# TensorE's loops over FFN units written out, and the attention's weighing, scores and weight splits put in another order, in a float32 decoder trunk on one core

### Which function is being tuned?

```python
def conv_ffn(h, w_up, w_conv, b_conv, w_down):
    g, u = jnp.split(h @ w_up, 2, axis=-1)
    g = causal_dwconv(g, w_conv) + b_conv
    return (jax.nn.silu(g) * u) @ w_down

x = x + short_conv_mixer(rmsnorm(x, norm_mix[0]), a_w_in[0], a_conv[0], a_w_out[0])
x = x + conv_ffn(rmsnorm(x, norm_ffn[0]), ...)
k, v = jnp.split(rmsnorm(x, kv_norm) @ w_kv, 2, axis=-1)      # 8 heads of 128
q = rmsnorm(x, norm_mix[1]) @ b_w_q[0]
s = q @ k.T * 128 ** -0.5 - slope[h] * (pos_q - pos_k)        # causal, per head
o = softmax(s) @ v
x = x + o @ b_w_o[0]
x = x + conv_ffn(rmsnorm(x, norm_ffn[1]), ...)
return rmsnorm(x, final_norm)
```

### What does the change do?

- TensorE's `Fori` over units 3 to 10 is replaced by straight code for the same units; the loops of the other engines stay.
- `head_bank`: heads 0 to 5 alternate by pair between `acc[0]` and `acc[1]` (before: always `acc[1]`; heads 6 and 7 keep `pair[0]`). The scores of heads 4 and 5 wait for `mix_lo` of heads 0 and 1; the other scores have no wait on `mix_lo` any more.
- TensorE weighs the previous pair of heads after the whole K projection, not after its first half, and in the last step after the scores of heads 6 and 7. The output projection takes its token tile 1 first, then tile 0.
- ScalarE and VectorE take the K sum and split ahead of `heads_mixed` and softmax; at the end of the attention `hi_ahead(2)`, `lo_ahead(2)` and `hi(O0 + 2)` change places, and VectorE's `row_max` goes ahead of `heads_mixed`.
- ScalarE splits the third slot of the two FFN openings and of the V stage before the second pair of `h_hi` of the boundary, not after. In the V stage both engines take `v(0, 0)` ahead of the split of slot `V0 + 3`.

```diff
--- before.py
+++ after.py
@@ -249,7 +249,7 @@
 
         def head_bank(h):
 
-            return pair[0][:, h % 2, :] if h >= NH - 2 else acc[1][h % 2][:]
+            return pair[0][:, h % 2, :] if h >= NH - 2 else acc[h // 2 % 2][h % 2][:]
 
         block = ctx.enter_context(nc.Block())
 
@@ -399,6 +399,7 @@
                 for h in range(2):
                     square(r + 1, 1, h)
                 if n < 5:
+                    hi((FFN[0], V0, FFN[1])[r] + 2)
                     for h in range(2):
                         h_hi(n, 1, h)
                     load_gain(n + 1)
@@ -450,7 +451,6 @@
 
             def ffn(l):
                 s, U = FFN[l], l * UNITS
-                hi(s + 2)
                 copy_opening(s, 0, l + 1, 2 if l == 0 else 5)
                 hi(s + 3)
                 copy_opening(s, 1, l + 1, None)
@@ -554,9 +554,8 @@
             boundary(1, 2)
 
 
-            hi(V0 + 2)
+            v(0, 0)
             hi(V0 + 3)
-            v(0, 0)
             v(0, 1)
             hi(KQ0)
             v(1, 0)
@@ -586,23 +585,23 @@
                     act.activation(mix_hi[:, 2 * p + e, :], head_bank(2 * p + e)[:, 0:256], ACT.Copy).then_inc(mix_hi_ready, 1)
 
             for p in range(NH // 2 - 1):
+                kq_copy(2 * p + 2)
+                kq(2 * p + 2)
                 if p:
                     heads_mixed(p - 1)
-                kq_copy(2 * p + 2)
                 exp(2 * p)
                 exp(2 * p + 1)
                 hi(KQ0 + 2 * p + 5)
-                kq(2 * p + 2)
                 kq_copy(2 * p + 3)
                 kq(2 * p + 3)
                 heads_probs(p)
                 if p < NH // 2 - 2:
                     hi(KQ0 + 2 * p + 6)
-            hi_ahead(2)
+            hi(O0 + 2)
             heads_mixed(NH // 2 - 2)
             exp(NH - 2)
             exp(NH - 1)
-            hi(O0 + 2)
+            hi_ahead(2)
             heads_probs(NH // 2 - 1)
             hi(O0 + 3)
             heads_mixed(NH // 2 - 1)
@@ -898,27 +897,27 @@
                                       mix_hi[:, 2 * p + e, :].bitcast(F32), ALU.subtract).then_inc(mix_lo_ready, 1)
 
             for p in range(NH // 2 - 1):
+                kq_whole(2 * p + 2)
+                kq(2 * p + 2)
                 if p:
                     heads_mixed(p - 1)
-                kq_whole(2 * p + 2)
                 row_max(2 * p)
                 row_max(2 * p + 1)
                 normal_probs(2 * p)
                 normal_probs(2 * p + 1)
                 lo(KQ0 + 2 * p + 5)
-                kq(2 * p + 2)
                 kq_whole(2 * p + 3)
                 kq(2 * p + 3)
                 heads_probs(p)
                 if p < NH // 2 - 2:
                     lo(KQ0 + 2 * p + 6)
-            lo_ahead(2)
-            heads_mixed(NH // 2 - 2)
             row_max(NH - 2)
             row_max(NH - 1)
+            heads_mixed(NH // 2 - 2)
             normal_probs(NH - 2)
             normal_probs(NH - 1)
             lo(O0 + 2)
+            lo_ahead(2)
             heads_probs(NH // 2 - 1)
             lo(O0 + 3)
             heads_mixed(NH // 2 - 1)
@@ -1100,10 +1099,9 @@
                 gate_up(l, 2)
                 pe.wait_ge(squared, step4(2 * l + 1, 1, 1))
                 down(l, 2)
-                with pe.Fori(0, TURNS) as turn:
-                    for j in range(3, 3 + LOOPED):
-                        gate_up(l, j, turn)
-                        down(l, j, turn)
+                for j in range(3, UNITS):
+                    gate_up(l, j)
+                    down(l, j)
                 j = UNITS - 2
                 U = l * UNITS + j
                 finish(FFN[l] + 3 * UNITS - 2, act_pair(j), (act_lo_ready, U + 1), act_pair(j + 1), (act_lo_ready, U + 2), next_n)
@@ -1180,8 +1178,8 @@
                 e, par = h % 2, h // 2 % 2
                 dst = head_bank(h)
                 pe.wait_ge(kq_lo_ready, 2 * (h // 2) + 2)
-                if h >= 2:
-                    pe.wait_ge(mix_lo_ready, KD // 2 + h - 1)
+                if NH - 4 <= h < NH - 2:
+                    pe.wait_ge(mix_lo_ready, KD // 2 + h - 3)
                 K = (kq_hi[:, par, 0, 256 * e:256 * e + 256], kq_lo[:, par, 0, 256 * e:256 * e + 256])
                 Q = (kq_hi[:, par, 1, 256 * e:256 * e + 256], kq_lo[:, par, 1, 256 * e:256 * e + 256])
                 split_matmul(dst[:, 0:P], ([q[:, 0:P] for q in Q], [k[:, 0:P] for k in K]), True, True)
@@ -1208,11 +1206,12 @@
                 sK, sQ = KQ0 + 2 * p + 2, KQ0 + 2 * p + 3
                 wait_slot(sK)
                 pe.wait_ge(kq_sum, 2 * p + 1)
-                project(sK, 0, hA, 0)
+                for e in range(2):
+                    last = project(sK, 0, hA, e)
+                last.then_inc(slot_done, 1)
                 if p:
                     weigh(2 * p - 2)
                     weigh(2 * p - 1)
-                project(sK, 0, hA, 1).then_inc(slot_done, 1)
                 scores(2 * p)
                 scores(2 * p + 1)
                 pe.wait_ge(kq_sum, 2 * p + 2)
@@ -1227,20 +1226,19 @@
 
             p = NH // 2 - 1
             wait_slot(O0)
-            pe.wait_ge(mix_lo_ready, KD // 2 + 2)
-            out_rows_of(0, 0)
+            pe.wait_ge(mix_lo_ready, KD // 2 + 4)
+            out_rows_of(0, 1)
+            scores(2 * p)
+            scores(2 * p + 1)
             weigh(2 * p - 2)
             weigh(2 * p - 1)
-            scores(2 * p)
-            scores(2 * p + 1)
             wait_slot(O0 + 1)
-            pe.wait_ge(mix_lo_ready, KD // 2 + 4)
-            out_rows_of(1, 0)
+            out_rows_of(1, 1)
             pe.wait_ge(mix_lo_ready, KD // 2 + 6)
-            out_rows_of(0, 1).then_inc(slot_done, 1)
+            out_rows_of(0, 0).then_inc(slot_done, 1)
             transpose_probs(2 * p)
             transpose_probs(2 * p + 1)
-            out_rows_of(1, 1).then_inc(slot_done, 1)
+            out_rows_of(1, 0).then_inc(slot_done, 1)
             weigh(2 * p)
             weigh(2 * p + 1)
             finish(O0 + 2, mix_pair(2), (mix_lo_ready, KD // 2 + 6), mix_pair(3), (mix_lo_ready, KD // 2 + 8), 4)
```

### Where does the old version spend its time?

One profiled execution on the slowest core, in us unless ns is written; L12 is line 12 of the kernel. 1 busy time (PEld: TensorE's weight loads), 2 busy tenths in 40 slices (PEclk: granted clock), 3 DMA queues, 4 the chain that ended last, 5 costly groups with the idle time before them and its releaser, 6 DMA issues.

```text
span 602.9 us, 8168 instructions
## 1 busy us (share of the span) xinstructions
PE 585.9 (97%) x3119; PEld 501.0 (83%) x3119; DVE 421.4 (70%) x508; ACT 314.7 (52%) x380; POOL 10.1 (2%) x22
## 2 busy tenths in 40 slices
PE   8999999999999999999999898799999999999995
PEld 6988888888888888888878787588888888888884
DVE  4687976677766666668767777677676666666664
ACT  6543563575554544555536646545675445544541
POOL 2000000000000000000100000000000000000000
PEclk9999999999999999999999989799999999999998
DMA  9986558446556655564566324253666545655001
GB/s 294 347 273 214 205 175 278 155 160 204 185 180 201 210 185 172 200 209 145 170 209 244 141 70 141 71 177 137 209 210 210 189 169 202 208 166 183 0 0 70
DMA packets 80911, 107.99 MB, mean 179 GB/s; under 512 B 1833, under 2 KB 71665, under 8 KB 80882
## 3 DMA queue, kind: packets, MB, share of 16 engines
q1 hardware_dynamic: 80160, 104.97, 52.5%
q10 hardware_dynamic: 722, 2.63, 1.2%
HBM read 106.54 MB, written 1.05 MB: 178 GB/s over the span
## 4 chain that ended last, share of the span: by engine, by line
PE 91%; DVE 5%; ACT 3%; issue 1%; POOL 0%; DVEq 0%; ACTq 0%; POOLq 0%
PE pair L951 34%; PE pair L952 17%; PE acc L993 8%; PE acc L995 8%; PE acc L997 8%; PE pair L935 3%; PE pair L937 3%; PE pair L936 3%; PE pair L1007 2%; DVE wgt L620 2%; PE acc L935 1%; PE acc L937 1%; PE acc L936 1%; ACT wgt L359 1%; PE acc L1116 1%
## 5 line engine op out<-in xcount | busy, mean ns | idle before, releaser
L951 PE MATMUL pair<-hA,wgt 128*128 128x512 f32 x864 | 306.0, 399 | 0.0
L620 DVE TENSOR_TENSOR wgt<-raw,wgt 128x2048 fp32r<-128x2048 f32 x94 | 215.0, 2291 | 63.7 <-ACT wgt L359 63.6
L952 PE MATMUL pair<-hA,wgt 128*128 128x256 f32 x864 | 242.1, 280 | 0.0
L951 PEld LDWEIGHTS pair<-hA,wgt 128*128 128x128 f32 x864 | 163.0, 189 | 38.8
L359 ACT ACTIVATE wgt<-raw 128x2048 fp32r<-128x2048 f32 x94 | 179.4, 1912 | 26.2 <-PE acc L997 22.8
L952 PEld LDWEIGHTS pair<-hA,wgt 128*128 128x128 f32 x864 | 163.6, 189 | 0.6
L993 PE MATMUL acc<-wgt,kq_hi 128*128 128x512 f32 x160 | 49.8, 393 | 0.0
L995 PE MATMUL acc<-wgt,kq_hi 128*128 128x512 f32 x160 | 49.7, 392 | 0.0
L997 PE MATMUL acc<-wgt,kq_lo 128*128 128x512 f32 x160 | 49.3, 390 | 0.0
L426 ACT ACTIVATE scratch<-scratch 128x512 f32<-128x512 f32 x22 | 13.9, 632 | 59.7 <-DVE scratch L698 59.7
L440 ACT ACTIVATE scratch<-pair 128x512 f32<-128x512 f32 x20 | 11.9, 595 | 59.9 <-PE pair L952 59.9
(11 more groups left out here) (143 smaller groups left out, 613.3 us busy)
## 6 DMA issues: line engine op xcount, KB each, us to landing
raw<-in_ffn_w_up SPq DMA_DIRECT2D x44, 1024.0 KB, 5.1
raw<-in_ffn_w_down SPq DMA_DIRECT2D x22, 1024.0 KB, 4.8
raw<-in_a_w_in SPq DMA_DIRECT2D x11, 1024.0 KB, 10.6
raw<-in_w_kv SPq DMA_DIRECT2D x8, 1024.0 KB, 5.2
raw<-in_a_w_out SPq DMA_DIRECT2D x4, 1024.0 KB, 5.0
raw<-in_b_w_q SPq DMA_DIRECT2D x4, 1024.0 KB, 5.5
raw<-in_b_w_o SPq DMA_DIRECT2D x4, 1024.0 KB, 5.2
raw<-in_a_w_in SPq DMA_DIRECT2D x2, 512.0 KB, 6.4
```

What stands on the lines that cost most here:

```text
L620: dve.tensor_tensor(wlo, raw[:, s % RAW, :], whi.bitcast(F32), ALU.subtract).then_inc(w_lo_ready, 2 if s + 1 in AHEAD else 1)
L951: pe.matmul(dst.rearrange("p (a n) -> p a n", a=2), whi[:, w], hid[:, :, k, :], start=k == 0, stop=False)
L952: last = pe.matmul(dst[:, 0:S], wlo[:, w], hid[:, 0, k, :], start=False, stop=k == KD - 1)
```

### How long did it take before?

| | before |
|---|---|
| time, median of 3 runs | 604.84 us (603.85 to 605.86) |
| profiled execution, its own time | 604.68 us |
| its span | 602.9 us |
| mean granted TensorE clock | 0.988 |
| TensorE (PE) busy | 585.9 us, 97% |
| TensorE weight load (PEld) busy | 501.0 us, 83% |
| VectorE (DVE) busy | 421.4 us, 70% |
| ScalarE (ACT) busy | 314.7 us, 52% |
| HBM over the span | 178 GB/s |

### What happened to the run time?

The edit saved 1.2% of the run time.

The changed kernel takes 597.48 us (median of 4 runs, 597.16 to 598.77) against 605.35 us before (4 runs, 603.85 to 606.12); the ratio is 0.9877, with a 95% interval of 0.9858 to 0.9897. It is 7.9 us faster, where 13.3 us were forecast, and lies 0.5 us above the upper end of the range. The ratios of the experiments leave out two slow executions: one of ten with TensorE's loop alone written out (965.86 us) and one of ten with the loops of all engines written out (1170.12 us).

The account below looks back on a forecast made before the run. TensorE was taken to bound the kernel, busy for 585.9 of 602.9 us. Gains of 9.0 us (waits), 4.4 (clock) and 3.2 (loop) made 16.6, less about 3.3 given back: 591.5 us, between 588.5 and 597 us.

Parts of the forecast that it names:

- the clock as a term of its own: Attention: low granted clock behind two of TensorE's waits goes, at most about 5.1 us, taken as a gain of 4.4 us.
- 1.3 us of this gain back to low clock in the last step: Last attention step: low clock behind the new wait for the last K and Q split costs about 1.3 us.
- the wait before the last scores: Scores of heads 6 and 7: they need the last K and Q split, which VectorE finishes late; about 2 us of waiting.
- the V stage: V stage: the earlier third split removes TensorE's wait of 1.0 us there.
- The earlier third split: V stage and FFN openings: it removes the V stage's 1.0 us wait; the FFN openings gain nothing.
- the price of TensorE's loop: FFN units 3 to 10: pairs take 0.3529 us inside the loop, 0.3466 us ahead of it; writing it out saves 3.2 us.
- what the moved softmax gives back: Attention: about 3.3 us given back, all in the last step; no late probabilities in the sum.
- weighing 2.8 us later covers a wait of at most 1.9 us: Attention: another half K projection, about 2.8 us, between transposes and weighing covers TensorE's three waits for split probabilities, 5.5 us.
- its strongest way to the other side: VectorE late for probabilities or weight slots, written-out code arriving slowly: about 5 us per pair of heads, 608 us; slower 0.03.

### Why was the prediction wrong?

**The main cause of the measured gain.** The change made the kernel faster by 7.9 us (605.35 to 597.48 us, ratio 0.9877), and in the traces all of it lies in the attention (93.0 to 86.0 us) and the V stage (27.1 to 25.9 us). In the attention TensorE's waits fell only from 8.0 to 5.1 us; the other 4.1 of its 7.0 us are, by difference, the clock's. Before, the granted clock had means of 0.79 from 344 to 352 us and 0.83 from 380 to 400 us, half of full speed, 1.2 GHz, for about 10 us in sum, behind a wait of 1.8 us and behind waits of 1.9 and 2.5 us close together; a second wait of 1.8 us between them, up to 363.8 us, left it at 1.00. After the change it is 1.00 throughout the attention, though 5.1 us of waits are left, the longest 2.0 us.

**What was right: the clock as a term of its own.** The forecast charged 4.4 us to the half clock behind the waits; 4.1 us came back, by difference. At half clock a projecting pair of matmuls (512 and 256 columns) took 0.64 us from start to start, against some 0.347 us at 2.4 GHz; two of each from the same slot of the kernel before:

```profile
348.33 0.63 PE L951 MATMUL pair<-hA,wgt 128*128 128x512 f32 x1
...
348.97 0.63 PE L951 MATMUL pair<-hA,wgt 128*128 128x512 f32 x1
...
350.34 0.40 PE L951 MATMUL pair<-hA,wgt 128*128 128x512 f32 x1
...
350.69 0.39 PE L951 MATMUL pair<-hA,wgt 128*128 128x512 f32 x1
```

So half clock cost 46% of the time that TensorE worked in it. Of the 10 us (about 3.4 and 6.5 us) it waited for some 0.7 us, and 46% of the rest is an estimate of 4.3 us, beside the 4.1 us by difference. The Trainium skill's page "TensorE: Matmul & The Clock Gate", section Terms, takes the penalty as the throttled time times one minus the clock's share, which is 50%. The trace shows 46% for these pairs, a little less. The forecast also gave 1.3 us of this gain back to low clock in the last step, and in the trace that did not come: the 2.0 us wait for `kq_lo` was left with the clock at 1.00. It may not always be so: three of the four executions had a mean clock of 0.998, and one, of 0.994, took 598.77 us, 1.1 us more than the next.

**What was right: the wait before the last scores, and the V stage.** The forecast estimated 2 us of waiting for the last K and Q split, and 2.03 us stand there. VectorE's order is as it said: its weight split ends at about 376.8 us, then come the sum and, at 378.11 us, the split. The V stage was to lose its 1.0 us wait; that wait is gone and the stage is 1.2 us shorter. No run had this part alone, but the stage took 25.9 and 26.0 us in the two traces with its new order, and 27.1 to 27.2 us in the five traces with its old one. The earlier third split did nothing in the FFNs, which had no wait at their openings.

**The first step that failed: the price of TensorE's loop.** The forecast compared 0.3466 us a pair ahead of the loop with 0.3529 us inside it, put the difference down to the loop, and took 3.2 us for writing it out. With only that loop written out the kernel took 605.1 us against 605.4 us (ratio 0.9996, 0.9978 to 1.0013), with the pairs still at 0.3529 us; with the loops of all four engines written out, 0.9999 (0.9983 to 1.0015). The term is 0 as far as can be measured, not 3.2 us, and the written-out code brought no loss either. The term was read from one stretch inside and one outside, which differ in more than the loop. The trace of the kernel before held a warning: the first eight pairs of unit 1 in the first FFN, from 116.4 us on and ahead of any loop, go at 0.353 us as well. With the accumulating slots of three units left out, projecting slots of 0.346 and of 0.353 us both came before any accumulating had begun. What sets the slower pace stays open.

**The second step that failed: what the moved softmax gives back.** The forecast followed TensorE's order alone: weighing 2.8 us later covers a wait of at most 1.9 us. For ScalarE and VectorE it took the new order to cost nothing but in the last step. But the chain between these two for a pair of heads, from VectorE's sum of one K projection to that of the next, takes 16.6 us in the changed kernel, more than TensorE's own work in that time (busy for 15.0 of 16.6 us). The change put the split of K ahead of the row maxima in that round; `mix_lo` stood ahead of them before the change too. So the probabilities came 0.6 to 1.0 us late for each of four transposes, 3.1 us in all, which the sum lacks. With the K split alone put back behind softmax these waits were 0.5 us, the round 15.8 us, and the kernel took 595.7 against 597.5 us. In the traces 0.8 us of this lie in the attention, where a low clock behind a wait of 2.6 us for `kq_lo` (mean 0.83 from 370 to 380 us) came in, and 1.1 us at the start, which has nothing to do with the order. The forecast had named late probabilities as its strongest way to the other side, at about 5 us a pair of heads; they came at 1.5 and 1.6 us for two pairs.

**The sum again.** 13.3 us forecast, less 3.2 us for the loop, less 3.1 us for the transposes, plus 1.3 us of low clock that was not given back, are 8.3 us. The traces show 8.2 us in the attention and V stage, and the timed difference is 7.9 us.

**Which part of the change did it.** Neither of the two parts that were run alone. With the scores of heads 6 and 7 freed of their wait and nothing else changed, the kernel gained 2.6 us (602.77 against 605.39 us). With the late weighing, the alternating banks and the new engine order of the first three steps alone it gained nothing that can be measured (0.9993, 0.9979 to 1.0007): the early low clock went, but the waits then crowded ahead of the last step, and the clock there fell to a mean of 0.74. These two (2.6 and 0.3 us between the medians) and the 1.2 us of the V stage make about 4.1 of the 7.9 us. No part that was run alone brings the other 3.8 us; they came in the whole change, whose trace has no low clock in the attention. The two parts were not run together without the new order of the last step, nor that order alone, so whether the 3.8 us come from the parts acting together or from this order stays open.

### What carries over to other kernels?

Price an idle gap of the bounding engine together with the clock that it had behind it, by stretch, since the sum of the waits alone does not give it: 5.1 us of waits in the attention brought no low clock in the changed kernel, 3.4 us of waits brought 3.4 us of half clock with its K split put back, and with the late weighing, the alternating banks and the new order of the first three steps alone, 6.9 us of waits came with as much low clock as 8.0 us before the change. When work is moved later on one engine, follow the round of the engines that feed it, with their new order, before calling the wait covered. A difference in pace between code in a loop and code ahead of it is no price of the loop until one kernel without the loop has been timed.

### What did the runs show of the hardware?

A hardware loop on TensorE, with waits whose values come from a register, cost nothing measurable over 16 units of 88 matmuls (ratio without it 0.9996, 0.9978 to 1.0013). Projecting slots of the same shapes ran either at 0.3465 or at 0.353 us a pair, at a granted clock of 1.00 in both. Waits of 1.0, 0.6 and 2.0 us within 8 us of each other left the clock at 1.00 in the changed kernel, while waits of 1.9 and 2.5 us within 6 us of each other before it were followed by about 6 us at 1.2 GHz. With the K split put back, a wait of 2.6 us, with one of 0.5 us some 3 us ahead of it, was followed by a mean clock of 0.83 from 370 to 380 us. In one and the same execution of the kernel before, a wait of 1.8 us that ended at 345.5 us was followed by about 3.4 us at 1.2 GHz, and another of 1.8 us that ended at 363.8 us by none. No run here separates the length of a wait from how close it stands to the others.
